# Last projection and layer norm of a hybrid decoder step: chunks of 400, 400 and 256 tokens, channel sums on GpSimd, ones products in TensorE's order

**Trace summary.** One profiled execution on the slowest core, in us unless ns is written; L12 is line 12 of the kernel. 1 busy time (PEld: TensorE's weight loads), 2 busy tenths in 40 slices (PEclk: granted clock), 3 DMA queues, 4 the chain that ended last, 5 costly groups with the idle time before them and its releaser, 6 DMA issues.

```text
span 1306.7 us, 17875 instructions
## 1 busy us (share of the span) xinstructions
PE 1224.2 (94%) x7673; PEld 1140.3 (87%) x7673; DVE 629.3 (48%) x795; ACT 408.5 (31%) x614; POOL 308.5 (24%) x171
## 2 busy tenths in 40 slices
PE   7999999999999979999999989999978899989874
PEld 7899998899999978888999889999967799978764
DVE  6656665551377777996215561100033324433554
ACT  5565555520122331222335421012222223220223
POOL 1121121121222213552664622222100022150000
PEclk9999999999999988999999989999999999989965
DMA  7111110344211011213322236341022222340022
GB/s 262 43 42 53 37 53 2 105 149 143 71 49 49 17 38 50 82 66 129 100 95 84 95 130 198 88 162 43 1 96 98 98 91 103 145 165 1 1 75 74
DMA packets 43167, 110.44 MB, mean 85 GB/s; under 512 B 5313, under 2 KB 25681, under 8 KB 40657
## 3 DMA queue, kind: packets, MB, share of 16 engines
q1 hardware_dynamic: 22832, 83.34, 17.8%
q10 hardware_dynamic: 20256, 25.97, 6.5%
HBM read 89.19 MB, written 20.11 MB: 84 GB/s over the span
## 4 chain that ended last, share of the span: by engine, by line
PE 85%; DVE 8%; ACT 3%; POOL 1%; issue 1%; SPq 1%; DMA 0%; ACTq 0%; DVEq 0%
PE bank L581 23%; PE bank L583 22%; PE bank L582 22%; PE bank L923 2%; PE bank L946 2%; PE bank L717 2%; PE bank L822 1%; PE bank L829 1%; PE bank L816 1%; DVE o_sum L1737 1%; PE bank L787 1%; PE bank L770 1%; DVE c_y L1364 1%; PE bank L789 1%; DVE a_row L1686 1%
## 5 line engine op out<-in xcount | busy, mean ns | idle before, releaser
L581 PE MATMUL bank<-xh,whi 128*128 128x352 f32 x1248 | 406.8, 326 | 11.3 <-DVE wlo L1391 8.4
L582 PE MATMUL bank<-xl,whi 128*128 128x352 f32 x1248 | 401.0, 321 | 0.0
L583 PE MATMUL bank<-xh,wlo 128*128 128x352 f32 x1248 | 400.8, 321 | 0.0
L512 POOL TENSOR_TENSOR wlo<-wraw,whi 128x1024 fp32r<-128x1024 f32 x85 | 217.2, 2559 | 747.2 <-ACT whi L1008 747.0
L581 PEld LDWEIGHTS bank<-xh,whi 128*128 128x128 f32 x1248 | 234.9, 188 | 17.5 <-DVE wlo L1391 8.4
L582 PEld LDWEIGHTS bank<-xl,whi 128*128 128x128 f32 x1248 | 235.2, 188 | 0.9
L583 PEld LDWEIGHTS bank<-xh,wlo 128*128 128x128 f32 x1248 | 234.7, 188 | 0.0
L581 PE MATMUL bank<-o_mh,whi 128*128 128x352 f32 (+2 forms) x456 | 152.6, 335 | 4.9 <-DVE ml L1397 4.4
L583 PE MATMUL bank<-o_mh,wlo 128*128 128x352 f32 (+2 forms) x456 | 150.4, 330 | 0.0
L582 PE MATMUL bank<-ml,whi 128*128 128x352 f32 (+2 forms) x456 | 150.0, 329 | 0.0
L1008 ACT ACTIVATE whi<-wraw 128x1024 fp32r<-128x1024 f32 x87 | 91.9, 1059 | 127.1 <-DVE o_part L1407 83.7
(11 more groups left out here) (250 smaller groups left out, 1675.9 us busy)
## 6 DMA issues: line engine op xcount, KB each, us to landing
wraw<-in_w_stream SPq DMA_DIRECT2D x92, 512.0 KB, 3.4
partial<-o_part ACTq DMA_DIRECT2D x48, 176.0 KB, 1.9
b_kv<-in_cache_k SPq DMA_DIRECT2D x8, 1024.0 KB, 4.8
b_kv<-in_cache_v SPq DMA_DIRECT2D x8, 1024.0 KB, 4.8
mix<-in_xT SPq DMA_DIRECT2D x8, 528.0 KB, 7.6
o_part<-in_xT ACTq DMA_DIRECT2D x24, 176.0 KB, 2.6
o_part<-partial ACTq DMA_DIRECT2D x24, 176.0 KB, 2.7
wraw<-in_h0T SPq DMA_DIRECT2D x8, 512.0 KB, 3.2
```

The source lines that it names most:

```text
L512: nc.gpsimd.tensor_tensor(lo_of(n), wraw[:, n % RAW, :], hi_of(n).bitcast(F32), ALU.subtract).then_inc(lo_done, 1)
L581: mm(out, lh, rh, start=first, stop=False)
L582: mm(out, lh, rl, start=False, stop=False)
L583: return mm(out, ll, rh, start=False, stop=last)
```

**Starting point.**

| what | value |
|---|---|
| time, median of 3 runs | 1309.0 us (1308.66 to 1309.63) |
| time of the profiled execution | 1308.5 us |
| span of the profiled execution | 1306.7 us |
| mean granted TensorE clock | 0.959 |
| busy: TensorE, VectorE, ScalarE, GpSimd | 94%, 48%, 31%, 24% |
| chain that ended last: TensorE, VectorE, ScalarE | 85%, 8%, 3% |
| first product of the last part starts | 1142.74 us |
| last product of the last part | 1286.73 us |

**Reference program.**

```python
    mix = jnp.concatenate([rg_out, ssd_out, xa_out], axis=-1) @ w_out.astype(f32)
    res = DEEPNORM_ALPHA * xf + mix
    mu = jnp.mean(res, axis=-1, keepdims=True)
    var = jnp.mean(jnp.square(res - mu), axis=-1, keepdims=True)
    y = (res - mu) * lax.rsqrt(var + LN_EPS) * ln_g.astype(f32) + ln_b.astype(f32)
```

**Change tried.** The last part runs in chunks of 400, 400 and 256 tokens. o_res holds all 1,056 tokens, and its three loads are issued together. GpSimd adds the blocks of a chunk one after another into o_acc. The ones product of the sums stands behind the next chunk's first block, that of the squares behind its fifth. VectorE centres and normalises in pieces (2, 2 and 4 per chunk) and adds the squares in three halving steps; in the last chunk the ones products run over all eight blocks of squares instead. In the first chunk the first half of the input tiles of blocks 0, 1 and 2 comes before the second half, with the transposes of the samples between. SyncE issues the stores; the phase end "O2" is gone.

```diff
-LN_COLS = ((0, 464), (464, 464), (928, 128))
+LN_COLS = ((0, 400), (400, 400), (800, 256))
 LN_W = LN_COLS[0][1]
+LN_PIECES = (2, 2, 4)
+LN_LAST = len(LN_COLS) - 1
...
-            o_sum = sb(c, "o_sum", [P, 2, LN_W])
+            o_acc = sb(c, "o_acc", [P, len(LN_COLS), LN_W])
+            o_dev = sb(c, "o_dev", [P, LN_W])
...
-            o_res = sb(c, "o_res", [P, 2, NT, LN_W])
+            o_res = sb(c, "o_res", [P, NT, T])
...
+        def ln_pieces(i):
+
+            each = NT // LN_PIECES[i]
+            return [(sum(LN_PIECES[:i]) + p, slice(each * p, each * p + each)) for p in range(LN_PIECES[i])]
...
             load_units(UNITS)
+            for i, (c0, w) in enumerate(LN_COLS):
+                for n, obs in ln_pieces(i):
+                    sp.wait_ge(ln_y, n + 1)
+                    sp.dma_start(O["y"][:, obs, c0:c0 + w], o_res[:, obs, c0:c0 + w]).then_inc(y_out, 16)
             sp.wait_ge(stored, 96)
+            sp.wait_ge(y_out, 16 * sum(LN_PIECES))
...
             lo_units(U_OSSD + AHEAD, UNITS)
+            for i, (c0, w) in enumerate(LN_COLS):
+                for ob in range(1, NT - (i == LN_LAST)):
+                    pool.wait_ge(out_added, 6 * NT + NT * i + ob + 1)
+                    if ob > 1:
+                        pool.wait_ge(ln_acc, (NT - 1) * i + ob - 1)
+                    gtt(o_acc[:, i, 0:w], o_acc[:, i, 0:w] if ob > 1 else o_res[:, 0, c0:c0 + w], o_res[:, ob, c0:c0 + w],
+                        ALU.add).then_inc(ln_acc, 1)
...
-            def out_normalised(after_step):
+            def out_normalised(turn_samples):
+
+
+                def product(i, ob, k):
+                    n, (c0, w), wc = NT * i + ob, LN_COLS[i], slice(k * P, (k + 1) * P)
+                    if k == 0:
                         if n < 6:
                             pe.wait_ge(gate_used, 9 * NT - (3 if n < 3 else 0))
                         else:
                             pe.wait_ge(out_added, 6 * NT + n - 5)
...
+                def sums(i):
+                    w = LN_COLS[i][1]
+                    pe.wait_ge(ln_acc, (NT - 1) * i + NT - 1)
+                    mm(bank[:, 6, 0:w], ones[:], o_acc[:, i, 0:w], start=True, stop=True).then_inc(ln_mean, 1)
+
+                def squares(i):
+                    w = LN_COLS[i][1]
+                    pe.wait_ge(ln_sq, i + 1)
+                    mm(bank[:, 7, 0:w], ones[:], o_sq[:, 0, 0:w], start=True, stop=True).then_inc(ln_var, 1)
+
+                for ks in (range(NT // 2), range(NT // 2, NT)):
+                    for obs in ((0, 1), (2,)):
+                        for k in ks:
+                            for ob in obs:
+                                product(0, ob, k)
+                    if ks[0] == 0:
+                        turn_samples()
+                for i in range(len(LN_COLS)):
+                    for ob in range(0 if i else 3, NT):
                         for k in range(NT):
-                            if n == 0:
-                                pe.wait_ge(mix_lo, 2 * NT + k + 1)
...
-                        if i and ob == 1:
+                            product(i, ob, k)
+                        if i and ob == 0:
                             sums(i - 1)
                         if i and ob == 4:
                             squares(i - 1)
-                sums(len(LN_COLS) - 1)
-                squares(len(LN_COLS) - 1)
+                c0, w = LN_COLS[LN_LAST]
+                pe.wait_ge(ln_acc, (NT - 1) * LN_LAST + NT - 2)
+                mm(bank[:, 6, 0:w], ones[:], o_acc[:, LN_LAST, 0:w], start=True, stop=False)
+                pe.wait_ge(out_added, 6 * NT + NT * len(LN_COLS))
+                mm(bank[:, 6, 0:w], ones[:], o_res[:, NT - 1, c0:c0 + w], start=False, stop=True).then_inc(ln_mean, 1)
+                for n, obs in ln_pieces(LN_LAST):
+                    pe.wait_ge(ln_sqd, n + 1)
+                    for ob in range(obs.start, obs.stop):
+                        last = mm(bank[:, 7, 0:w], ones[:], o_sq[:, ob, 0:w], start=ob == 0, stop=ob == NT - 1)
+                last.then_inc(ln_var, 1)
...
-            hi_units(U_OXA + NT - 1)
+            hi_units(U_OXA + SLOTS + 1)
...
+            for i, (c0, w) in enumerate(LN_COLS):
+                act.dma_start(o_res[:, :, c0:c0 + w], scratch[:, :, c0:c0 + w]).then_inc(res_in[i], 16)
+            hi_units(UNITS)
+            for i, (c0, w) in enumerate(LN_COLS):
+                for n, obs in ln_pieces(i):
+                    act.wait_ge(ln_off, n + 1)
+                    if i:
+                        act.wait_ge(ln_sq, i)
+                    fn(o_sq[:, obs, 0:w], o_res[:, obs, c0:c0 + w], ACT.Square).then_inc(ln_sqd, 1)
                 act.wait_ge(ln_var, i + 1)
-                fn(o_sum[:, 1, 0:w], bank[:, 7, 0:w], ACT.Sqrt, scale=1.0 / D, bias=eps[:, 0:1]).then_inc(ln_std, 1)
+                fn(o_dev[:, 0:w], bank[:, 7, 0:w], ACT.Sqrt, scale=1.0 / D, bias=eps[:, 0:1]).then_inc(ln_std, 1)
                 act.wait_ge(ln_in, 16)
+                for n, obs in ln_pieces(i):
+                    act.wait_ge(ln_norm, n + 1)
+                    for ob in range(obs.start, obs.stop):
+                        y = o_res[:, ob, c0:c0 + w]
                         last = fn(y, y, ACT.Identity, scale=o_ln[:, ob, 0:1], bias=o_ln[:, ob, 1:2])
                     last.then_inc(ln_y, 1)
...
+            def centre(i, p):
+
+                c0, w = LN_COLS[i]
+                obs = ln_pieces(i)[p][1]
+                res = o_res[:, obs, c0:c0 + w]
+                dve.wait_ge(ln_mean, i + 1)
+                stt(res, all_rows(bank[:, 6, 0:w], obs), -1.0 / D, res, ALU.mult, ALU.add).then_inc(ln_off, 1)
+
+            def add_squares(i):
 
                 w = LN_COLS[i][1]
-                dve.wait_ge(ln_sqd, i + 1)
-                nc.vector.tensor_reduce(o_sum[:, 1, 0:w], over_channels(o_sq[:, :, 0:w]), AX.X, ALU.add).then_inc(ln_sq, 1)
...
+                dve.wait_ge(ln_sqd, ln_pieces(i)[-1][0] + 1)
+                for h in (4, 2, 1):
+                    last = tt_(o_sq[:, 0:h, 0:w], o_sq[:, 0:h, 0:w], o_sq[:, h:2 * h, 0:w], ALU.add)
+                    if h > 1:
+                        own.did(last)
+                        own.settle()
+                last.then_inc(ln_sq, 1)
...
-                    if i and ob == 2:
-                        centre(i - 1)
-                    if i and ob == 3:
+                    if i and ob in (0, 1):
+                        centre(i - 1, ob)
+                    if i and ob == (3 if i < LN_LAST else 2):
                         add_squares(i - 1)
-                    if i and ob == 6:
-                        normalise(i - 1)
-                dve.wait_ge(out_added, 6 * NT + NT * (i + 1))
-                nc.vector.tensor_reduce(o_sum[:, 0, 0:w], over_channels(o_res[:, i % 2, :, 0:w]), AX.X,
-                                        ALU.add).then_inc(ln_sum, 1)
-            centre(len(LN_COLS) - 1)
-            add_squares(len(LN_COLS) - 1)
-            normalise(len(LN_COLS) - 1)
-            end_phase(dve, "O2")
+                    if i and ob == 4:
+                        inverse(i - 1)
+                    if i and ob in (5, 6):
+                        normalise(i - 1, ob - 5)
+            for p in range(LN_PIECES[LN_LAST]):
+                centre(LN_LAST, p)
+            inverse(LN_LAST)
+            for p in range(LN_PIECES[LN_LAST]):
+                normalise(LN_LAST, p)
```

More of the change, by code:

```diff
@@ L293, in hybrid_step @@
         part_out = [sem(f"part_out{i}") for i in range(PARTS)]
-        res_in, y_out = [sem("res_in0"), sem("res_in1")], [sem("y_out0"), sem("y_out1")]
+        res_in, y_out = [sem(f"res_in{i}") for i in range(len(LN_COLS))], sem("y_out")
         const_set, d_zero = sem("const_set"), sem("d_zero")
@@ L317, in hybrid_step @@
         z_sum, z_std, z_g = sem("z_sum"), sem("z_std"), sem("z_g")
-        ln_in, ln_sum, ln_mean = sem("ln_in"), sem("ln_sum"), sem("ln_mean")
+        ln_in, ln_acc, ln_mean = sem("ln_in"), sem("ln_acc"), sem("ln_mean")
         ln_off, ln_sqd, ln_sq = sem("ln_off"), sem("ln_sqd"), sem("ln_sq")
@@ L352, in hybrid_step @@
         phases = {name: i + 1 for i, name in enumerate(
-            ("R", "O0", "C", "K", "O1", "X", "O2"))}
+            ("R", "O0", "C", "K", "O1", "X"))}
         lo_by_dve = (0, 1)
@@ L681, in out_normalised @@
                             pe.wait_ge(*split_ready(U_OXA + ob))
-                        if i == len(LN_COLS) - 1 and ob == 0:
+                    if ob == 0:
+                        if i == 0:
+                            pe.wait_ge(mix_lo, 2 * NT + k + 1)
+                        if i == LN_LAST and k == 0:
                             pe.wait_ge(mix_lo, 3 * NT + 1)
-                        for k in range(NT):
-                            if n == 0:
-                                pe.wait_ge(mix_lo, 2 * NT + k + 1)
[L687 to L691, removed]
-                        if i and ob == 1:
```

(76 more changed lines are left out.)

**Predicted.** TensorE was taken to bound the last stage; 11 and 13.5 us off products, 17 off waits and some 7 off half clock end the last product near 1238.5 us, and a tail of about 19 gives 1259 us, range 1251 to 1272.

**After the run.** Change in run time: -3.7%.

The kernel after takes 1260.0 us (median, 1258.9 to 1260.8), the kernel before in the same comparison 1308.8 us (1308.6 to 1309.6). The ratio is 0.9625, 95% interval 0.9609 to 0.9642: 3.7% or 49 us faster.

The account below looks back on a forecast made before the run.

Parts of the forecast that it names:

- the sum: Last part: 11 us and 13.5 us off products, 17 off waits, some 7 off half-clock products; last product about 48.5 us earlier.
- 11 us for the two wide chunks: Products of the two wide chunks, narrowed from 464 to 400 columns: 2 x 192 x 0.029 = 11 us less.
- 13.5 us for the last: Last chunk's products: about 36 us (48 x 0.11 + 144 x 0.21) before against 22.5 at 256 wide, 13.5 less.
- 17 us of waits: TensorE's waits before 464-wide ones products (12.7 us) and for the last two tiles of ml (4.4 us): 17 less.
- 7 us of half clock: Ones products and first products that ran at half clock after a wait: some 7 us less, an estimate.
- the prediction's prices: TensorE products at full clock: about 0.21 us each at 464 wide, 0.182 at 400, 0.117 at 256, 0.11 at 128.
- The tail: Work after the last product: 19.6 us before; now 256 columns but without two reductions; 17 to 21 us, about 19.
- The end of the last product: TensorE's last product ends about 48.5 us earlier, near 1238.5 us instead of 1287.1.
- a clock at half through the last chunk: Clock falls to half for the 256-wide chunk: about 22 us come back, 1281 us; no chance of its own given.
- one at half through all three: A wait leaves the clock at half through all three chunks: 91 us more, 1350 us; called unlikely, slower overall 0.03.

**Why the prediction was right, and where its sum was wrong.**

**The time.** 1259 us was forecast within 1251 to 1272; 1260.0 us was measured. About 50 us less was forecast, 49 were measured. That it is met within 1 us is partly luck: the stream of the last part came out 1.8 us longer than the sum, began 2.4 us later, and the tail behind it came out 2.8 us shorter.

**The main cause.** In the kernel before, TensorE's stream ran through VectorE's reductions: it stood still 17.3 us in the last part (4.6 us at its start, for ml, the low parts of the inputs, and for weights; 12.7 us before the ones products of sums and squares), and after each wait of some 4 us it ran at half clock, in the 128-wide chunk until the end. After the change 0.8 us of waiting are left, the clock reads 1.00 from the first to the last product, and first product to last takes 97.6 us instead of 144.4. With the channel sums given back to one VectorE reduction per chunk, and nothing else undone, the kernel took 1275.6 us: 15 us of the 49 came back, the largest part that was undone by itself (9.8 us in the stream and 6.5 us in the tail of its profile). With the squares given back to reductions it took 1266.7 us, with the third chunk's partial sums loaded late 1267.9 us: 6 us each. The order of the first three blocks was not undone by itself, but two kernels with 400-wide chunks that both sum on VectorE show it: from the first product to the last add of the first chunk's blocks 43.3 us in the old order (1143.23 to 1186.53) and 36.7 us in the new one (1143.29 to 1180.03). The last adds, by VectorE, in the old order and in the new:

```profile
...
1186.53 0.57 DVE L1755 TENSOR_TENSOR o_res<-o_res,bank 128x400 f32<-128x400 f32 x1 [3.80 <-PE bank L583]
```

```profile
...
1180.03 0.57 DVE L1766 TENSOR_TENSOR o_res<-o_res,bank 128x400 f32<-128x400 f32 x1 [3.80 <-PE bank L596]
```

**Where the sum was wrong: its terms do not stand singly.** The prediction took 24.5 us off for products (11 us for the two wide chunks, 13.5 us for the last), beside 17 us of waits and 7 us of half clock. The 13.5 us are clock and not width: at full clock a 128-wide product took 0.112 us (old widths put back into the changed kernel) and a 256-wide one 0.118 us. For the whole change the sum came out: TensorE's stream got 46.8 us shorter, against 48.5 forecast. Taken singly its terms do not. With the new widths alone the kernel before gained 6 to 7 us (ratio 0.9953), though its products took 22 us less. Shorter chunks gave VectorE less product time to hide its reductions in: waits in the stream rose from 17.3 to 22.2 us, and the tail from 19.6 to 30.0 us, since its reductions then cover 256 columns. With everything changed but the widths the gain was some 8 us less than the whole, near what the prediction's prices give for widths at full clock throughout (11 us less for the wide chunks, 1.4 us more for the last). So shorter products counted in full only once TensorE hardly waited for VectorE, and the sum came out because the change took all of that away at once.

**The half clock.** That it came from standing still, as the prediction said, is shown: spare products put into TensorE's waits in the kernel before kept three 128-wide blocks at 1.00, and in the changed kernel with the old widths the 128-wide chunk ran at 1.00 from start to end. That filling the waits gives its price back is not: with the waits filled so, the kernel before gained 2 us. VectorE then stood 6.4 us for the third chunk's partial sums (5.5 us in the kernel before), and the clock fell again at the next wait. That load is a link of the chain which the prediction did not see. It names the early load nowhere, though loading late again cost 6 us.

**The tail.** 19 us were forecast, 17 to 21 as the range, and 16.2 measured. The prediction gave no price for the eight ones products over the squares, so what made the tail shorter than that is not settled. These products ran at full clock, 3.7 us in pieces beside ScalarE's squares; in the variant with VectorE's sums, where TensorE had stood before them, the same products took 6.5 us.

**The end of the last product.** Forecast near 1238.5 us, measured 1242.7. Of the 4.2 us, 2.4 are the later start of the last part, which varies from run to run, and 1.8 are the part itself (97.6 against the 95.8 that the sum gave).

**The ways to another end.** Neither a clock at half through the last chunk (22 us more) nor one at half through all three (91 us more) occurred. Where the clock did fall in a chunk of 256 or 400 columns it did not stay down: in the variant with VectorE's sums a wait of 3.7 us dropped the clock to 0.50, and it read 0.74 in the next 4 us and then 1.00 under 256-wide products. With the new widths alone in the kernel before it fell four times in the last part and came back each time.

Added up, the five parts measured or read singly come to some 42 of the 49 us (15, 8, 6, 6 and 7). They were undone one at a time and need not add; the rest (centring and gain in pieces, ones products one block earlier, stores from SyncE, the phase end left out) was not tried apart.

**What to carry to other kernels.**

A microsecond taken from the busiest engine counts only where its next wait does not grow by the same amount: before adding up such terms, follow each wait to the engine or transfer behind it and ask what that one does when the busy engine arrives earlier. Summing block by block as results come, on an engine with time to spare, takes a reduction out of the chain, where a faster or narrower one would only shorten it. Buffers that are reused force a late load; when the rest gets faster, that load may be the next thing waited for.

**What the runs showed of the hardware that was not expected.**

The clock, once at half, came back to 1.00 under 256, 400 and 464-wide streams 3 to 6 us after TensorE had started again, in every such case in the last parts of these kernels, and did not come back under 128-wide ones: in the kernel before the whole rest of the narrow chunk, up to 15 us of it without a pause, read 0.50, and so did the last 15 us of that chunk when spare products filled TensorE's waits. Yet 128-wide streams that began at full clock stayed there for 23 us (the chunk of the changed kernel with the old widths). The Trainium skill, page "TensorE: Matmul & The Clock Gate", section "What's actually happening", says that the clock is set by how busy the array has been recently and that sustained work releases the throttle. The wide chunks here agree; the 128-wide ones, sustained for 15 us at 0.50, do not, and the measurement decides. Why narrow products hold the full clock and do not regain it is not shown.

GpSimd's adds of 400 columns took 1.05 us, and 2.57 us where they fell beside VectorE's halving adds or its normalising products. The halving adds then took 4.18 us, instead of 3.46 where VectorE and not GpSimd made the channel sums. Timelines of VectorE and of GpSimd in the kernel after:

```profile
...
1200.40 4.18 DVE L1749 TENSOR_TENSOR o_sq<-o_sq 128x1600 f32<-128x1600 f32 x3
```

```profile
...
1200.57 2.57 POOL L593 TENSOR_TENSOR o_acc<-o_acc,o_res 128x400 f32<-128x400 f32 x1 [3.32 <-DVE o_res L1775]
...
1205.15 1.04 POOL L593 TENSOR_TENSOR o_acc<-o_acc,o_res 128x400 f32<-128x400 f32 x1 [2.02 <-DVE o_res L1775]
```

The first row is three adds of VectorE; the GpSimd add beside it takes 2.57 us, the one after it 1.04. The Trainium skill, page "SBUF — State Buffer", section "Who interferes with whom", says that a VectorE instruction with two SBUF inputs contends with a GpSimd instruction that reads SBUF; these rows agree. TensorE then waited 0.4 us for the VectorE adds.
